# Delta rule and sample attention of a hybrid decoder step: own PSUM banks for key products, no identity copies, key tiles reordered inside the transpose

## The chip, the core and the metric

One core of a Trainium2 chip runs the whole step. The metric is device time in microseconds, the median of the runs shown. Besides these times there is one profiled execution, whose trace is read below.

## The reference

One inference step of a two-layer decoder trunk for 256 prompt tokens and 8 samples of 4 new tokens, model width 1024, all in fp32. Layer 0 projects to a forgetting attention (8 heads of 64) and a gated delta rule (4 heads, 128 by 128), then runs a mixture of 32 experts; layer 1 is a chunked gated MLP and again the experts. Two pieces matter here. The samples attend to 1024 past tokens each, held in pages of 128 tokens:

```python
c_past = jnp.cumsum(logf_past.astype(jnp.float32), axis=1)
c_new = c_past[:, -1:] + jnp.cumsum(logf, axis=1)
cq = jnp.swapaxes(c_new, 1, 2)
s_past = jnp.einsum('nqhd,nkhd->nhqk', q, k_past).astype(jnp.float32) * scale
s_past = s_past + cq[..., :, None] - jnp.swapaxes(c_past, 1, 2)[:, :, None, :]
```

and the delta rule needs, per chunk, two key products with a decay and the inverse of a unit lower triangular matrix:

```python
decay = jnp.exp(jnp.where(incl, gc[..., :, None] - gc[..., None, :], -jnp.inf))
a_mat = jnp.where(strict, jnp.einsum('...id,...jd->...ij', kb, kc) * decay, 0.0)
t_mat = lax.linalg.triangular_solve(a_mat, eye, left_side=True, lower=True, unit_diagonal=True)
w_v = jnp.einsum('...ij,...je->...ie', t_mat, vb)
qk = jnp.where(incl, jnp.einsum('...id,...jd->...ij', qc, kc) * decay, 0.0)
```

## The kernel before

The program is written out by hand for each engine: five instruction streams with semaphores between them. Each engine works strictly in the order of its own stream, so what stands behind a waiting instruction waits too. TensorE writes to PSUM, eight banks of 128x512 floats, called `ps[:, bank, :]`; VectorE (DVE) and ScalarE (ACT) bring results from there to SBUF. An fp32 matmul is two instructions in the trace, a transpose is one.

Tokens come in three tiles, `TOK`: 128 and 128 prompt tokens, and the 32 sample tokens.

Sample attention (L912 to L1007). The 8 samples go in two groups of four (`grp`). In each group, keys come in eight batches of four tiles; a batch is one page of each of the four samples. SyncE loads a batch into one of four buffers `kbuf` with four DMAs (`k_batch`, L537), each after a register load of the page's number; from the fifth batch on it waits until the batch four before has been transposed. A page lies in SBUF so that a partition holds one quarter of each of 32 groups of four tokens. `k_transpose(n)` (L912) makes the 128x512 tile n, four transposes against the identity `ident`, into one of five banks (`kt_bank`). Its columns come in the order (32 rows a, 4 samples b), and `k_tile` on ScalarE (L1650, even tiles) and on VectorE (L2007, odd tiles) copies the tile to `kpT` with the order turned to (b, a). `kpT` holds one batch. `k_scores(t)` (L926) multiplies the queries `qz` with it, 16 matmuls of which four run side by side in strips of 32 columns of the array. TensorE issues, per batch: the scores of batch t-1 after the second tile of batch t, as tiles are transposed two ahead. Copies of a batch wait for `kpage_free`, which the scores of the batch before it raise. Between the groups stand the softmax, the transposes of the probabilities and their product with the values (L980 to L1007). POOL loads the values (L691). `past_sums` (L841), earlier, adds up forget gates: its matmuls at L850 read the mask `ut` with a rearranged moving operand, those at L853 read ones in plain order.

Delta rule. `gg`, the gates, are summed by matmuls (L1016 into banks 3 to 5, L1021 and L1022 into bank 6), copied out in small pieces (L2056, `dl_cols`), and VectorE forms decays `dDT` with 12 operations (L2064), which ScalarE exponentiates. TensorE computes for each token tile i the products key by key (w = 0) and key by query (w = 1) into banks 0 and 1 (L1032), the same banks for every tile, so tile i waits until VectorE has multiplied tile i-1 with its decay (L2080, for the sample tile also L2077). VectorE then fills `dT` and `dTT` with copies of the identity (L2084, L2085), six in all.

The inverse (L1039 on TensorE, L2096 on VectorE) has seven levels for the prompt tiles and two for the sample tile. `inv_m(l)` masks `dLT` for the level (L2092). Per level and tile: U = M T (L1046, bank `inv_ps(i, 0)`), VectorE multiplies with beta into `dU` (L2101), then two products with U (L1053 for `dT`, L1055 for its transpose `dTT`), which VectorE subtracts (L2110, L2112). Semaphores: `dl_mt`, `dl_u_ps`, `dl_u`, `dl_t_ps`, `dl_t`.

What follows is the state, the output projection, the experts and layer 1. Weights come through a ring of slots that SyncE refills when TensorE has used one (L441).

Of the kernel before, what the change touches and what calls it, by code (L numbers as in the profile page):

```python
# [7 lines left out]
ALU = mybir.AluOpType  # L8
# [3 lines left out]
P = 128  # L12
# [8 lines left out]
NPAIR = HA // 2  # L21
# [53 lines left out]
def build(nc, t):  # L75

    ctx = ExitStack()
    with ctx:
# [319 lines left out]
        def inv_ps(i, w):  # L398

            m = TOK[i][1]  # L400
            if i < 2:
                return ps[:, 2 * w + i, :].rearrange("p (h c) -> p h c", h=HB)
            return ps[0:m, 6 + (w > 0), (w == 2) * P:(w == 2) * P + HB * m].rearrange("p (h c) -> p h c", h=HB)

        def kt_bank(n):

            return 3 + (n % 5 if n < 32 else n % 2 if n < 36 else (n - 36) % 5)
# [298 lines left out]
        def _(pe):  # L706
# [205 lines left out]
            def k_transpose(n):  # L912
                t = n // 4
                if n % 4 == 0:
                    pe.wait_ge(s_k[t % 4], 64 * (t // 4 + 1))
                if kt_before(n) >= 0:
                    pe.wait_ge((s.kt_act, s.kt_dve)[kt_before(n) % 2], kt_before(n) // 2 + 1)
                for c in range(NPAIR):
                    last = tr(ps[:, kt_bank(n), P * c:P * (c + 1)], kbuf[t % 4][:, n % 4, P * c:P * (c + 1)], ident[:, :])  # L919
                last.then_inc(s.kt_ps, 1)  # L920
# [106 lines left out]
            for i, (r0, m) in enumerate(TOK):  # L1027
                if i:
                    pe.wait_ge(s.dl_kk, 2 * i)
                for w in range(2):  # L1030
                    for h in range(HB):
                        last = mm(ps[0:m, w, P * h:P * h + m], cv[:, 4 + h, r0:r0 + m],  # L1032
                                  cv[:, (4 if w == 0 else 0) + h, r0:r0 + m], start=True, stop=True)
                last.then_inc(s.dl_kk_ps, 1)
# [4 lines left out]
            for l in range(7):  # L1039
                for i in inv_tiles(l):  # L1040
                    pe.wait_ge(s.dl_mt, inv_no(l, i))
                    pe.wait_ge(s.dl_t, 1 + (2 * inv_no(l - 1, i) if l else 0))
                    u = inv_ps(i, 0)
                    m = TOK[i][1]
                    for h in range(HB):
                        last = mm(u[:, h, :], dMT[0:m, i, h, 0:m], dT[0:m, i, h, 0:m], start=True, stop=True)  # L1046
                    last.then_inc(s.dl_u_ps, 1)
                for i in inv_tiles(l):
                    m = TOK[i][1]
                    pe.wait_ge(s.dl_u, inv_no(l, i))  # L1050
                    for h in range(HB):
                        if l < 6:
                            mm(inv_ps(i, 1)[:, h, :], dTT[0:m, i, h, 0:m], dU[0:m, i, h, 0:m], start=True, stop=True)  # L1053
                    for h in range(HB):
                        last = mm(inv_ps(i, 2)[:, h, :], dU[0:m, i, h, 0:m], dTT[0:m, i, h, 0:m],  # L1055
                                  start=True, stop=True)
                    last.then_inc(s.dl_t_ps, 1)

            pe.wait_ge(s.dl_scaled, 2)
            pe.wait_ge(s.dl_t, 3 + 2 * inv_no(5, 1))  # L1060
            for i, (r0, m) in enumerate(TOK):
# [448 lines left out]
        def _(act):  # L1510
# [139 lines left out]
            def k_tile(m):  # L1650
                act.wait_ge(s.kt_ps, m + 1)
                if m >= 4 and m % 4 == 0:
                    act.wait_ge(s.kpage_free, m // 4)
                A_(kpT[:, m % 4].rearrange("p c (b a) -> p c a b", b=4),  # L1654
                   ps[:, kt_bank(m), :].rearrange("p (c a b) -> p c a b", c=NPAIR, b=4), ACT.Copy).then_inc(s.kt_act, 1)

# [200 lines left out]
        def _(dve):  # L1857
# [149 lines left out]
            def k_tile(m):  # L2007
                dve.wait_ge(s.kt_ps, m + 1)
                if m >= 4 and m % 4 == 1:
                    dve.wait_ge(s.kpage_free, m // 4)  # L2010
                V.tensor_copy(kpT[:, m % 4].rearrange("p c (b a) -> p c a b", b=4),  # L2011
                              ps[:, kt_bank(m), :].rearrange("p (c a b) -> p c a b", c=NPAIR, b=4)).then_inc(s.kt_dve, 1)

# [55 lines left out]
            for i in range(3):  # L2069
# [3 lines left out]
                for w, dst in ((0, dLT), (1, dQK)):  # L2073
                    src = ps[0:m, w, :].rearrange("p (h c) -> p h c", h=HB)[:, :, 0:m]
                    if i == 2 and w:
# [5 lines left out]
            dve.wait_ge(s.dl_kk, 6)  # L2081
            idb = bc(ident[:, :].rearrange("p (o c) -> p o c", o=1), [P, HB, P])
            for i in range(3):
                ch(V.tensor_copy(dT[:, i], idb))  # L2084
                last = V.tensor_copy(dTT[:, i], idb)  # L2085
            last.then_inc(s.dl_t, 1)
            dve.wait_ge(s.dl_t, 1)

# [8 lines left out]
            for l in range(7):  # L2097
# [8 lines left out]
                for i in inv_tiles(l):  # L2106
                    m = TOK[i][1]
                    dve.wait_ge(s.dl_t_ps, inv_no(l, i))
                    if l < 6:
# [3 lines left out]
                        .then_inc(s.dl_t, 1)  # L2113
            dve.wait_ge(s.dl_t, 3 + 2 * inv_no(5, 1))

# [402 lines left out]
```

## Time and profile before

| | us |
|---|---|
| median of three runs | 1143.77 |
| lowest, highest | 1142.59, 1146.39 |
| profiled execution | 1149.0 |
| its span in the trace | 1147.4 |
| TensorE busy in it | 1049.6 (91%) |
| VectorE busy | 428.2 (37%) |
| ScalarE busy | 237.1 (21%) |

The profiled execution is above the three timed runs, and its span is 1.6 us shorter than its time. Instructions are named by the line of the kernel that issues them. PE is TensorE's matmul, PEld its weight load. A number in brackets behind a row is the idle time of the engine before it and who ended it. Matmuls overlap, so the duration of one is longer than the time from one start to the next.

### The profile page before, as it was taken

The numbers are of one execution on the slowest core, as the hardware profiler recorded it, in microseconds if no ns is written. First come the engines' busy times: TensorE is split into PE (matmuls) and PEld (weight loads), VectorE is DVE, ScalarE is ACT, GpSimd is POOL, SyncE is SP. The second block draws the span as 40 slices with busy tenths as digits, with TensorE's granted clock in tenths as the row PEclk, the third lists the DMA queues.
The fourth block names the chain that finished last, engine by engine and source line by source line (L and its number), as shares of the span: only waits on it lengthen the run. The fifth ranks groups of instructions, "written<-read, shape, count | busy, mean of one in ns | idle before, by whom it ended". The sixth has DMA issues, their size and how long they took to land.

```text
span 1147.4 us, 17840 instructions
## 1 busy us (share of the span) xinstructions
PE 1049.6 (91%) x6712; PEld 608.2 (53%) x6712; DVE 428.2 (37%) x1099; ACT 237.1 (21%) x503; POOL 88.7 (8%) x199
## 2 busy tenths in 40 slices
PE   8999998897698999999897999999999999989796
PEld 7877666654598436544343444444444654534341
DVE  2633253533585433534252420125001435333334
ACT  3321124633400113111000031131100421100002
POOL 6333041032000000000000000000000000000000
PEclk9899998998799989999898999999999999989999
DMA  9661174785910158899999995325333869999994
GB/s 291 177 187 40 38 237 141 208 292 201 326 41 1 63 187 346 350 421 420 421 420 418 406 304 183 115 82 220 119 110 110 368 268 421 420 421 421 419 420 166
DMA packets 86862, 292.61 MB, mean 255 GB/s; under 512 B 15971, under 2 KB 52379, under 8 KB 57806
## 3 DMA queue, kind: packets, MB, share of 16 engines
q1 hardware_dynamic: 72308, 267.63, 60.9%
q0 software_dynamic: 5152, 17.05, 4.8%
q10 hardware_dynamic: 9306, 6.67, 1.9%
q8 instruction: 57, 0.93, 0.3%
q14 instruction: 39, 0.32, 0.1%
HBM read 286.17 MB, written 5.16 MB: 254 GB/s over the span
## 4 chain that ended last, share of the span: by engine, by line
PE 75%; DMA 12%; DVE 7%; ACT 3%; issue 2%; SPq 1%; ACTq 0%; DVEq 0%
DMA arena<-in_moe_w_up 11%; PE ps L1400 10%; PE ps L799 10%; PE ps L1221 10%; PE ps L1207 8%; PE ps L1490 4%; PE ps L1254 3%; PE ps L1271 2%; PE ps L746 2%; PE ps L737 1%; PE ps L765 1%; PE ps L996 1%; PE ps L1393 1%; PE ps L932 1%; PE ps L919 1%
## 5 line engine op out<-in xcount | busy, mean ns | idle before, releaser
L1207 PE MATMUL ps<-lvl,htok 128*128 128x128 f32 (+3 forms) x768 | 138.8, 310 | 7.7 <-DVE x L2317 7.7
L1221 PE MATMUL ps<-arena,hT 128*32 128x512 f32 x1024 | 124.8, 635 | 21.9 <-DMA arena<-in_moe_w_up 21.9
L1207 PEld LDWEIGHTS ps<-lvl,htok 128*128 128x128 f32 (+1 forms) x768 | 104.9, 187 | 49.5 <-issue 16.5
L799 PE MATMUL ps<-hT,arena 128*128 128x288 f32 x448 | 114.2, 417 | 0.0
L1400 PE MATMUL ps<-arena,hT 128*128 128x512 f32 x256 | 112.7, 601 | 0.0
L799 PEld LDWEIGHTS ps<-hT,arena 128*128 128x128 f32 x448 | 86.8, 195 | 26.7 <-issue 1.7
L1221 PEld LDWEIGHTS ps<-arena,hT 128*32 128x32 f32 x1024 | 34.0, 116 | 97.3 <-issue 95.4
L1400 PEld LDWEIGHTS ps<-arena,hT 128*128 128x128 f32 x256 | 48.9, 192 | 60.8 <-issue 60.8
L1271 PE MATMUL ps<-arena 128*128 128x512 f32 x128 | 63.1, 618 | 4.4 <-DVE x L2311 4.4
L2303 DVE TENSOR_SCALAR hT<-ps,nw 128x128 f32<-128x128 f32 (+1 forms) x64 | 22.7, 355 | 106.3 <-PE ps L1207 106.1
L1254 PE MATMUL ps<-arena 128*32 128x512 f32 x512 | 58.2, 595 | 1.3 <-ACT arena L1757 1.3
L1490 PE MATMUL ps<-arena 128*128 128x512 f32 x112 | 51.8, 605 | 0.0
L1745 ACT ACTIVATE hT<-ps,nw 128x128 f32<-128x128 f32 (+1 forms) x64 | 23.7, 371 | 133.0 <-PE ps L1207 133.0
L2011 DVE COPY arena<-ps 128x512 f32<-128x512 f32 x32 | 33.1, 1105 | 33.8 <-PE ps L932 27.7
L919 PE MATMUL ps<-ident,arena 128*128 128x128 f32 x256 | 37.9, 302 | 6.6 <-DMA arena<-in_cache_k 5.2
L691 POOL DMA_DIRECT2D arena<-in_cache_v x64 | 33.9, 529 | 121.9 <-issue 68.8
L1654 ACT ACTIVATE arena<-ps 128x512 f32<-128x512 f32 x32 | 33.3, 1155 | 45.2 <-PE ps L932 40.7
L1271 PEld LDWEIGHTS ps<-arena 128*128 128x128 f32 x128 | 21.6, 188 | 39.2 <-DVE x L2311 17.3
L2317 DVE TENSOR_TENSOR x<-x,ps 128x512 f32<-128x512 f32 x64 | 41.1, 684 | 3.1 <-PE ps L1271 2.6
L674 POOL DMA_DIRECT2D lfp<-in_cache_logf x64 | 34.3, 536 | 57.7 <-issue 57.7
L919 PEld LDWEIGHTS ps<-ident,arena 128*128 128x128 f32 x256 | 31.1, 153 | 12.2 <-DMA arena<-in_cache_k 6.1
L2375 DVE COPY arena<-ps 128x512 f32<-128x512 f32 x16 | 11.1, 692 | 70.3 <-PE ps L1254 70.3
(450 smaller groups left out, 1236.1 us busy)
## 6 DMA issues: line engine op xcount, KB each, us to landing
arena<-in_moe_w_gate SPq DMA_DIRECT2D x64, 1024.0 KB, 18.7
arena<-in_moe_w_up SPq DMA_DIRECT2D x64, 1024.0 KB, 20.0
arena<-in_moe_w_down SPq DMA_DIRECT2D x64, 1024.0 KB, 21.1
arena<-in_cache_k SPq DMA_DIRECT2D x64, 256.0 KB, 3.3
arena<-in_cache_v POOLq DMA_DIRECT2D x64, 256.0 KB, 3.8
arena<-in_w_in_odd SPq DMA_DIRECT2D x16, 1024.0 KB, 10.1
arena<-in_w_in_even SPq DMA_DIRECT2D x14, 1024.0 KB, 8.5
arena<-in_w_out_odd SPq DMA_DIRECT2D x8, 1024.0 KB, 7.0
```

What stands on the lines that cost most here:

```text
L674: pool.dma_start(lfp[:, grp, pg, bass.ds(bl * 8, 8)], cl[bass.ds(page, 1)].rearrange("a r h -> r (a h)")).then_inc(s.bias_pages, 16)
L691: pool.dma_start(vquad[gi:P:4, qd, bl].rearrange("p j c -> p (j c)"), cvp[bass.ds(page, 1)].rearrange("a (p j) h d -> (a p) (j h d)", j=4))\
L799: last = mm(ps[:, c % 4, 0:T], w[:, k, P * (c % 2):P * (c % 2 + 1)], hT[:, k, :], start=k == 0, stop=k == KD - 1)
L919: last = tr(ps[:, kt_bank(n), P * c:P * (c + 1)], kbuf[t % 4][:, n % 4, P * c:P * (c + 1)], ident[:, :])
L1207: last = mm(ps[:, row_bank(k), 0:w], htok[0:m, i, P * k:P * (k + 1)], pl[0:m, i, 0:w], start=i == 0, stop=i == 2)
L1221: last = mm(ps[EC * j:EC * (j + 1), q % 2, :], xgT[q % 2][:, k, EC * j:EC * (j + 1)], ring[:, sl:sl + 2, DE * k:DE * (k + 1)], start=k == ...
L1254: last = mm(ps[EC * j:EC * (j + 1), 3 + hf, :], avT[:, q % 2, f, EC * j:EC * (j + 1)], w[:, f, 512 * hf:512 * (hf + 1)], start=f == 0, sto ...
L1271: mm(ps[:, row_bank(j), :], pwT[:, q % 2, P * i:P * (i + 1)], ysb[:, 512 * hf:512 * (hf + 1)], start=True, stop=True).then_inc(s.o_ps, 1)
L1400: last = mm(ps[:, bank, :], hT[:, k, P * i:P * (i + 1)], ring[:, oslot(2 * n):oslot(2 * n) + 2, QC * k:QC * (k + 1)], start=k == 0, stop=k ...
L1490: mm(ps[:, b, :], uT[:, c, P * (b // 2):P * (b // 2 + 1)], w[:, e, 512 * (b % 2):512 * (b % 2 + 1)], start=c == 0, stop=False)
L1654: A_(kpT[:, m % 4].rearrange("p c (b a) -> p c a b", b=4), ps[:, kt_bank(m), :].rearrange("p (c a b) -> p c a b", c=NPAIR, b=4), ACT.Copy) ...
L2317: V.tensor_tensor(xs, xs, ps[:, row_bank(j), :], ALU.add).then_inc(s.xadd, 1)
```

## The change

Three edits. In sample attention the transposes read the identity in the order (b, a), `ident.rearrange("p (a b) -> p b a", b=4)`, so that the tile in PSUM already has the order that `kpT` wants, and both `k_tile` copy it without a rearrangement. In the delta rule a helper `kk_ps` gives each token tile banks of its own for its key products: 0 and 1, 2 and 7, and bank 6 for the sample tile; the wait for `dl_kk` between tiles goes, and the sample tile waits for `dl_cols` instead. The identity copies go: at level 0 the matmuls take `ident` where they took `dT` and `dTT`, the product for `dT` (L1053) is left out, and VectorE writes `dT` = I - `dU` and `dTT` = I minus the product in PSUM.

```diff
+        def kk_ps(i, w):
+            m = TOK[i][1]
+            b, o = ((0, 0), (1, 0))[w] if i == 0 else ((2, 0), (7, 0))[w] if i == 1 else (6, P * (w + 1))
+            return ps[0:m, b, o:o + HB * m].rearrange("p (h c) -> p h c", h=HB)
@@ k_transpose
-                    last = tr(ps[:, kt_bank(n), P * c:P * (c + 1)], kbuf[t % 4][:, n % 4, P * c:P * (c + 1)], ident[:, :])
+                    last = tr(ps[:, kt_bank(n), P * c:P * (c + 1)], kbuf[t % 4][:, n % 4, P * c:P * (c + 1)],
+                              ident.rearrange("p (a b) -> p b a", b=4))
@@ TensorE, key products
             for i, (r0, m) in enumerate(TOK):
-                if i:
-                    pe.wait_ge(s.dl_kk, 2 * i)
+                if i == 2:
+                    pe.wait_ge(s.dl_cols, 1)
                 for w in range(2):
                     for h in range(HB):
-                        last = mm(ps[0:m, w, P * h:P * h + m], cv[:, 4 + h, r0:r0 + m],
+                        last = mm(kk_ps(i, w)[:, h, :], cv[:, 4 + h, r0:r0 + m],
                                   cv[:, (4 if w == 0 else 0) + h, r0:r0 + m], start=True, stop=True)
@@ TensorE, inverse
                     pe.wait_ge(s.dl_mt, inv_no(l, i))
-                    pe.wait_ge(s.dl_t, 1 + (2 * inv_no(l - 1, i) if l else 0))
+                    if l:
+                        pe.wait_ge(s.dl_t, 2 * inv_no(l - 1, i))
                     for h in range(HB):
-                        last = mm(u[:, h, :], dMT[0:m, i, h, 0:m], dT[0:m, i, h, 0:m], start=True, stop=True)
+                        last = mm(u[:, h, :], dMT[0:m, i, h, 0:m], dT[0:m, i, h, 0:m] if l else ident[0:m, 0:m],
+                                  start=True, stop=True)
...
-                        if l < 6:
+                        if 0 < l < 6:
                             mm(inv_ps(i, 1)[:, h, :], dTT[0:m, i, h, 0:m], dU[0:m, i, h, 0:m], start=True, stop=True)
                     for h in range(HB):
-                        last = mm(inv_ps(i, 2)[:, h, :], dU[0:m, i, h, 0:m], dTT[0:m, i, h, 0:m],
+                        last = mm(inv_ps(i, 2)[:, h, :], dU[0:m, i, h, 0:m], dTT[0:m, i, h, 0:m] if l else ident[0:m, 0:m],
@@ ScalarE, k_tile
-                A_(kpT[:, m % 4].rearrange("p c (b a) -> p c a b", b=4),
-                   ps[:, kt_bank(m), :].rearrange("p (c a b) -> p c a b", c=NPAIR, b=4), ACT.Copy).then_inc(s.kt_act, 1)
+                A_(kpT[:, m % 4].rearrange("p c t -> p (c t)"), ps[:, kt_bank(m), :], ACT.Copy).then_inc(s.kt_act, 1)
@@ VectorE, k_tile
-                V.tensor_copy(kpT[:, m % 4].rearrange("p c (b a) -> p c a b", b=4),
-                              ps[:, kt_bank(m), :].rearrange("p (c a b) -> p c a b", c=NPAIR, b=4)).then_inc(s.kt_dve, 1)
+                V.tensor_copy(kpT[:, m % 4].rearrange("p c t -> p (c t)"), ps[:, kt_bank(m), :]).then_inc(s.kt_dve, 1)
@@ VectorE, key products and inverse
-            idb = bc(ident[:, :].rearrange("p (o c) -> p o c", o=1), [P, HB, P])
-            for i in range(3):
-                ch(V.tensor_copy(dT[:, i], idb))
-                last = V.tensor_copy(dTT[:, i], idb)
-            last.then_inc(s.dl_t, 1)
-            dve.wait_ge(s.dl_t, 1)
+
+            def idb(m):
+                return bc(ident[0:m, 0:m].rearrange("p (o c) -> p o c", o=1), [m, HB, m])
...
+                    if l == 0:
+                        dve.wait_ge(s.dl_u, inv_no(0, i))
+                        V.tensor_tensor(dT[0:m, i, :, 0:m], idb(m), dU[0:m, i, :, 0:m], ALU.subtract).then_inc(s.dl_t, 1)
+                        dve.wait_ge(s.dl_t_ps, inv_no(0, i))
+                        V.tensor_tensor(dTT[0:m, i, :, 0:m], idb(m), inv_ps(i, 2), ALU.subtract).then_inc(s.dl_t, 1)
+                        continue
```

## Rows read from the trace of the kernel before

**Rows 1.** The page's slices: GB/s moved in each of 40 slices of 28.7 us.

```profile
GB/s 291 177 187 40 38 237 141 208 292 201 326 41 1 63 187 346 350 421 420 421 420 418 406 304 183 115 82 220 119 110 110 368 268 421 420 421 421 419 420 166
```

**Rows 2.** Chain of waits, experts of layer 0: start us, us, what.

```profile
540.29 20.39 DMA arena<-in_moe_w_up
```

**Rows 3.** Timeline, one batch: start us, us, engine line, form, count [idle before, ended by].

```profile
204.15 1.08 PE L932 MATMUL ps<-arena 128*32 128x128 f32 x32 [0.36 <-DVE arena L2011]
...
205.16 2.08 PE L919 MATMUL ps<-ident,arena 128*128 128x128 f32 x16
205.35 2.12 ACT L1654 ACTIVATE arena<-ps 128x512 f32<-128x512 f32 x2 [1.35 <-PE ps L932]
...
207.60 1.08 PE L932 MATMUL ps<-arena 128*32 128x128 f32 x32 [0.36 <-ACT arena L1654]
```

**Rows 4.** Instructions of L850 and L853: ns min/median/max, first and last start.

```profile
L850 PE MATMUL ps<-cum,lfp x32: 387/406/425, 168.9 to 175.0; 128*32 128x128 f32 x32
...
L853 PE MATMUL ps<-cum,arena x28: 270/281/295, 169.3 to 175.3; 128*32 128x128 f32 x28
```

**Rows 5.** Timeline of TensorE in `past_sums`, second group.

```profile
174.07 0.87 PE L850 MATMUL ps<-cum,lfp 128*32 128x128 f32 x9
174.52 0.42 PE L853 MATMUL ps<-cum,arena 128*32 128x128 f32 x6
```

**Rows 6.** Timeline of TensorE, sample attention: scores and transposes.

```profile
197.27 1.08 PE L932 MATMUL ps<-arena 128*32 128x128 f32 x32
...
221.52 1.08 PE L932 MATMUL ps<-arena 128*32 128x128 f32 x32 [1.27 <-ACT arena L1654]
...
228.03 1.97 PE L919 MATMUL ps<-ident,arena 128*128 128x128 f32 x8 [0.40 <-ACT arena L1654]
...
245.25 2.04 PE L919 MATMUL ps<-ident,arena 128*128 128x128 f32 x16
...
267.68 1.09 PE L919 MATMUL ps<-ident,arena 128*128 128x128 f32 x8 [2.97 <-DMA arena<-in_cache_k]
...
273.50 1.08 PE L932 MATMUL ps<-arena 128*32 128x128 f32 x32 [1.21 <-DVE arena L2011]
```

**Rows 7.** The page's costliest groups: form, count | busy us, mean ns | idle before.

```profile
L1271 PE MATMUL ps<-arena 128*128 128x512 f32 x128 | 63.1, 618 | 4.4 <-DVE x L2311 4.4
L1254 PE MATMUL ps<-arena 128*32 128x512 f32 x512 | 58.2, 595 | 1.3 <-ACT arena L1757 1.3
...
L2375 DVE COPY arena<-ps 128x512 f32<-128x512 f32 x16 | 11.1, 692 | 70.3 <-PE ps L1254 70.3
L1762 ACT ACTIVATE arena<-ps 128x512 f32<-128x512 f32 x16 | 9.6, 597 | 53.1 <-PE ps L1254 53.1
```

**Rows 8.** Timeline of SyncE's queue, key loads in group 0.

```profile
205.03 14.37 SPq L549 DMA_DIRECT2D arena<-in_cache_k  x12
```

**Rows 9.** Timeline, key products and identity copies of the delta rule.

```profile
296.78 2.05 PE L1032 MATMUL ps<-arena 128*128 128x128 f32 x16
...
300.46 1.27 DVE L2080 TENSOR_TENSOR arena<-ps,arena 128x512 f32<-128x512 f32 x2
...
301.78 2.56 PE L1032 MATMUL ps<-arena 128*128 128x128 f32 x16 [2.95 <-DVE arena L2080]
...
306.83 0.28 DVE L2080 TENSOR_TENSOR arena<-ps,arena 32x128 f32<-32x128 f32 x1 [1.16 <-PE ps L1032]
...
307.82 0.43 DVE L2084 COPY arena<-ident 128x512 f32<-128x512 f32 x1
...
310.34 1.48 DVE L2092 TENSOR_TENSOR arena<-arena,lvl 128x512 f32<-128x512 f32 x3
```

**Rows 10.** Timeline of VectorE, level 0 of the inverse and level 1's start.

```profile
315.88 1.47 DVE L2092 TENSOR_TENSOR arena<-arena,lvl 128x512 f32<-128x512 f32 x3
...
321.71 0.69 DVE L2101 TENSOR_TENSOR arena<-ps,sm 128x512 f32<-128x512 f32 x1
```

**Rows 11.** Windows: us, busy us (and count) per engine, granted clock, DMA share, GB/s.

```profile
310.00:313.40 3.40, 2.11 (x10) 2.14 (x11) 1.82 (x5) 1.62 (x5) 0.00 (x0) 0.50 1.02 424
```

More of the change, by code:

```diff
@@ L1059, in _ @@
             pe.wait_ge(s.dl_scaled, 2)
-            pe.wait_ge(s.dl_t, 3 + 2 * inv_no(5, 1))
+            pe.wait_ge(s.dl_t, 2 + 2 * inv_no(5, 1))
             for i, (r0, m) in enumerate(TOK):
@@ L2073, in _ @@
                 for w, dst in ((0, dLT), (1, dQK)):
-                    src = ps[0:m, w, :].rearrange("p (h c) -> p h c", h=HB)[:, :, 0:m]
+                    src = kk_ps(i, w)
                     if i == 2 and w:
@@ L2113, in _ @@
                         .then_inc(s.dl_t, 1)
-            dve.wait_ge(s.dl_t, 3 + 2 * inv_no(5, 1))
+            dve.wait_ge(s.dl_t, 2 + 2 * inv_no(5, 1))
             for i in range(2):
```

## The prediction

> **What bounds the kernel now.** Read first the throughput row of the page, then the chain of waits, then the timeline of the two stages that the change touches. The chain is mostly TensorE's; inside the expert layers it also names the weight transfers, some 20 us at a time in slices at 420 GB/s [rows 1, 2]. Those stretches are fed by slots that TensorE frees, and between 344 and 373 us (the thirteenth slice of 40) the queues move 1 GB/s, because everything allowed has landed and only the output projection frees more [rows 1]. So whatever the two stages before 365 us gain or lose moves all that follows, transfers included; I take the passage as 1 to 1.
>
> In **sample attention** (190 to 275 us) a batch is four key tiles: 16 transposes, four copies of 512 columns (two on ScalarE, two on VectorE), 32 score matmuls. The SBUF tile of copied keys holds one batch, so the copies of batch t wait for the scores of t-1, and the scores of t wait for the copies. In steady state the rows show just this ring: scores at 204.15 and 207.60, so 3.45 us a batch: 2.12 us for two copies, 1.08 us for the scores, 0.25 us of hand-over. TensorE idles 0.36 of it; freed of the copies it would need 3.05 to 3.1 us [rows 3].
>
> In the **delta rule** (297 to 321 us) TensorE and VectorE take turns: key products of token tile 0 at 296.78, tile 1 not before 301.78, since all share two banks, then six copies of the identity from 307.82, then the mask products at 310.34, on which the first matmuls of the inversion wait [rows 9].
>
> **The copies** become contiguous reads and writes. The same shape copied straight takes 0.692 us on VectorE and 0.597 on ScalarE, against 1.05 and 1.06 now [rows 3, 7]. Alone this gives at most 0.36 us a batch, since TensorE is next. It gives less over a group: batches come from SyncE, whose queue needs 14.37 us for 12 loads, the last of them issued 13.9 us after the first: 1.26 each, 5.0 us for the four of a batch [rows 8], slower than TensorE eats them. Four buffers cover this, but at 267.68 the transposes have waited 2.97 us for keys that no faster copy brings sooner [rows 6].
>
> **The transposes** keep their number, but their moving operand, the identity, is now read in steps of four floats. No transpose here does that; the nearest row is the matmul of L850, which reads a 128x128 mask in exactly this order (inner index in steps of four). It lasts 406 ns at the median where L853, same shape and stationary width, contiguous, lasts 281 [rows 4]. An fp32 matmul is two instructions and these run in four column strips side by side: eight L850 instructions, two per strip, pass between 174.07 and the first L853 at 174.52, so 0.22 us each; contiguous transposes pass in 0.11 (16 in 2.08 us, 0.27 of it the tail of the last, some 0.05 a tile lost at waits) [rows 3, 5]. That is half the rate. The unknown: L850 runs four strips at once, a transpose one. Four strips cost contiguous reads nothing (595 against 618 ns for 512 columns) [rows 7], so I read the price as that of one stream and take 0.22. Bounds: 0.11 (the strips pay together what one alone wouldn't) and 0.22 at full clock. At half clock a contiguous transpose already takes 0.213 (eight in 1.97 us against 1.09) [rows 6]; I take no increase there, bound 0.43.
>
> The Trainium skill, Advanced Engine Details and Errata, section SBUF Cachelines, says that SBUF lines are 16 bytes and that fewer than two hits on a line costs rate; a step of four floats hits each line once. It speaks against this part of the change, and the trace's 406 against 281 ns agrees; by it the sum is the one below.
>
> Now **batch by batch**. TensorE needs 16 x 0.22 = 3.5, with the scores and gap of 1.1: 4.6 us a batch. Copies end 0.7 to 0.8 after their transpose and never last. Group 0: tiles 0 to 3 run at half clock, unchanged. Scores 0 move from 197.27 to 198.1 (eight transposes of 0.22 for 0.11). Scores 6 follow six batches later at 225.7, scores 7 after two more tiles (1.0 + 1.75) and one copy (0.8) at 229.3, against 221.52 [rows 6]: **+7.8**. Keys: in 4.6 us TensorE eats a batch, in 5.0 SyncE issues one, and four are there at the start, so over a group of eight the lead of four batches shrinks by under 2 us: no wait. Group 1: the first two tiles at half clock; tile 38 starts at 245.25 as now (all counted from the group's own start). Five batches of 4.6 bring tile 58 to 268.3, scores 14 to 271.9, and two tiles and a copy later scores 15 to 275.5, against 273.50 [rows 6]: **+2.0**. It is little because the waits for keys (2.97 us at 267.68) and the half clock behind them are absorbed: tile 60 is wanted at 270.0, and its keys, there at 267.7 now, are issued 0.7 later. The second tile pairs between groups lie under softmax or at half clock: 0. Sum of the stage **+9.8**, bounds -0.9 (no price) and +16.6 (32 transposes at half clock 0.213 dearer too).
>
> **Own banks** for the key products. Tile 1 follows tile 0 at 298.8, tile 2 at 300.9 (16 in 2.05); its new wait is for the small copies out of bank 6, which VectorE makes before its decay operations, with nothing late behind it. VectorE is next: it can't start before 300.46, when its 12 decay operations are over, and then runs 1.27 for tile 0, as much for tile 1, and 1.0 for tile 2 (306.83 to the first copy at 307.82), ending at 304.0 instead of 307.8 [rows 9]: -3.8. **No identity copies:** -2.5 (307.82 to 310.34). Mask product and inversion then start 6.3 earlier. **Level 0** loses its 24 matmuls of L1053, and T is formed from U in SBUF. By rows VectorE orders it: its mask products end at 317.35 (315.88 + 1.47), then four operations of about 0.65 and two for the small tile, of 0.27 by their size (a quarter of the columns, bounds 0.16 and 0.4), end at 320.5; now they end where the next level's first product with beta starts, at 321.71 [rows 10]: -1.2. The added operation reads SBUF only and costs as much as the one it replaces. Matmuls against the identity have the same shape as against T: 0. Sum **-7.5**. The clock: TensorE idles between the small tile's products and this inversion in both kernels, and now starts it at the lower of its two levels (0.50, 1.2 GHz) [rows 11]; its 24 first matmul instructions then go in up to half the time. I take 0; as an estimate from half of some 4 us of matmuls, less what VectorE needs anyway, the bound is -2.7. The gain can fail by 1 if hand-overs I count as hidden show.
>
> **Sum:** +9.8 - 7.5 = +2.3. The profiled execution took 1149.0 us around a span of 1147.4, and the median of the three runs is 1143.77, so its 5 us above them belong to that execution; the difference is laid on the median: **1146.1 us**. Its own range, with both parts 1.5 to 2 off: 1143 to 1149.
>
> **Rivals.**
> A. *A step of four is free for a transpose.* For: no row has a single strip read so; against: L850. Then group 0 runs at 3.05 a batch until tile 28, which waits for keys as it does now; after it only the shorter last copy counts, -0.5; group 1 alike up to 267.68, -0.4. With -7.5: -8.4, 1135.4, down to 1133 if the clock helps. Chance 0.22. The Trainium skill, SBUF — State Buffer, section Door 1, can be read this way: it calls a stride of 4 fp32 still free. By that sentence the time is rival A's.
> B. *A middle price*, 0.165 us: 3.7 a batch. Scores 7 at 223.2 (+1.7); group 1 stays under the key supply (+0.4). With -7.5: -5.4, 1138.4. Chance 0.08.
> C. *The step doubles the price at half clock as well:* tiles 0 to 3 and 34 to 37 (32 transposes) take 0.43 for 0.213, and every key wait that lets the clock fall costs double. It decides if these 32 add over 1 us; in full +6.8: 1152.9. For: the price may be counted in TensorE's cycles; against: the rate of 0.22 looks like that of the memory. Chance 0.10.
> D. *The delta part doesn't pay:* VectorE's order hides the banks and only the copies go, -2.5 to -4: 1149.6 to 1151.1. Against: rows give VectorE's work 3.8 us of holes. Chance 0.05.
> The forecast keeps 0.55.
>
> **Chances.** A measurement of this kernel can tell about 0.3%, 3.4 us. Faster than 1140.3: A and B, 0.30. Slower than 1147.2: C, D and 0.12 of the forecast's own range: 0.27. Same: the rest of the forecast, 0.43. Range 8 in 10: 1134.5 to 1150.5, which leaves out the fast end of A and the far part of C and D.
>
> **What would show it.** In the changed profile: the transposes of keys at about 400 ns instead of 273, score blocks 4.6 us apart, copies of 0.69 and 0.60 us, no wait for cache_k in either group; scores 15 start near 283.3 (273.50 + 9.8). Delta: key products of tiles 0 to 2 in one run of about 5 us, the first mask product 7.3 us after the first key product, not 13.6, and level 1 about 1.2 nearer to it. If the transposes still last 273 ns and the batches are 3.05 apart, A holds; if the eight transposes at half clock take nearly 3.7 us, C.

## The result and the profile after

The changed kernel takes **1148.4 us** (median of 14 executions, 1145.13 to 1149.93), the kernel before 1144.42 (14 executions, 1138.32 to 1147.82). The ratio is 1.0039, 95% interval 1.0022 to 1.0055: 4.5 us slower, between 2.5 and 6.3. The forecast was 1146.1, +2.3. Here and below, a difference in us is the measured ratio applied to the median before. The ratio isn't that of the two medians, which differ by 4.0 here.

The two profiled executions seem to say the opposite, a span of 1146.3 us after and 1147.4 before. That isn't a contradiction: a trace is one execution, and the kernel before varies by 9.5 us. Its second trace below (e7) has a span of 1138.3, the second one of the changed kernel (e11) 1146.4. Of the first pair of traces, the attention stage is 15.5 us longer after and the delta stage 8.1 shorter, together +7.4. The rest goes the other way: 4.0 us ahead of the first transpose, 1.6 between the inversion and the output projection, 3.3 from there to the router, and 0.4 back behind it. All that follows compares stretches between two landmarks within each trace, and takes totals from the timed runs.

**Sample attention.** Timeline of TensorE after, group 0 (start us, us, engine line, form, count, [idle before, ended by]); a batch is 16 transposes (L924, was L919) and 32 score matmuls (L938, was L932):

```profile
189.84 3.78 PE L949 MATMUL ps<-arena 32*128 32x512 f32 x4
...
194.66 2.07 PE L924 MATMUL ps<-ident,arena 128*128 128x128 f32 x8
196.66 1.94 PE L938 MATMUL ps<-arena 128*32 128x128 f32 x32
...
207.18 1.08 PE L938 MATMUL ps<-arena 128*32 128x128 f32 x32
208.19 3.88 PE L924 MATMUL ps<-ident,arena 128*128 128x128 f32 x16
212.01 1.08 PE L938 MATMUL ps<-arena 128*32 128x128 f32 x32
...
230.39 1.08 PE L938 MATMUL ps<-arena 128*32 128x128 f32 x32 [0.88 <-DVE arena L2018]
```

The scores are 4.83 us apart (207.18 to 212.01) where they were 3.45 [rows 3], and no bracket stands behind them: the ring of copies no longer holds TensorE, TensorE holds everything else. VectorE shows it from the other side. Its copies now last 0.69 us and not 1.05, and it sits idle before each. One wait is ended by the scores that free `kpT`, the next by the transposes (timeline of VectorE after, same stretch):

```profile
208.40 0.69 DVE L2018 COPY arena<-ps 128x512 f32<-128x512 f32 x1 [2.26 <-PE ps L938]
210.27 0.69 DVE L2018 COPY arena<-ps 128x512 f32<-128x512 f32 x1 [1.18 <-PE ps L924]
```

The transposes one by one (instructions of L924 after: ns min/median/max, first and last start), and of L919 before, the same view:

```profile
L924 PE MATMUL ps<-ident,arena x256: 388/409/474, 186.1 to 283.8; 128*128 128x128 f32 x128
```

```profile
L919 PE MATMUL ps<-ident,arena x256: 272/273/476, 190.0 to 271.9; 128*128 128x128 f32 x128
```

The median goes from 273 to 409 ns; the maximum stays where it was (476, 474). The stepped transposes start 0.23 us apart, within a tile and from one tile to the next, where contiguous ones start 0.109 apart. At the lower clock, tile 4 and 5 after still start 0.23 apart, and contiguous ones 0.213. Group 1 runs at the same pace, from tile 38 at 253.17 to scores 15 at 285.04, 31.87 us where it took 28.25 [rows 6]. Among the waits of TensorE in the stage after (waited for: us in total, times, longest) none is for keys:

```profile
PE ps L992 <- ACT arena L1669: 2.9, 4, 1.6
PE ps L938 <- DVE arena L2018: 1.8, 2, 0.9
PE ps L924 <- DVE hT L2006: 0.9, 1, 0.9
```

**Delta rule.** Timeline after, key products (L1038), their readers on VectorE, the mask products (L2095), level 0's first matmuls (L1053), its last operations and level 1's beta product (L2104):

```profile
308.32 4.46 PE L1038 MATMUL ps<-arena 128*128 128x128 f32 x48
...
312.00 2.66 DVE L2086 TENSOR_TENSOR arena<-ps,arena 128x512 f32<-128x512 f32 x5
...
315.38 1.48 DVE L2095 TENSOR_TENSOR arena<-arena,lvl 128x512 f32<-128x512 f32 x3
...
316.22 4.31 PE L1053 MATMUL ps<-ident,arena 128*128 128x128 f32 x24 [3.44 <-DVE arena L2095]
...
325.01 0.67 DVE L2104 TENSOR_TENSOR arena<-ps,sm 128x512 f32<-128x512 f32 x1
```

Three tiles of key products are one run of 4.46 us; VectorE goes from its decay operations to the mask products without a hole of over 0.1 us. The first mask product comes 7.06 us after the first key product, where it took 13.56 [rows 9]. But the 24 matmuls of L1053 still take 4.31 us, at a granted clock of 0.50 (windows after: us, busy us and count of PE, PEld, DVE, ACT, POOL, granted clock, DMA share, GB/s):

```profile
308.30:311.30 3.00, 3.00 (x29) 2.98 (x27) 2.77 (x15) 1.06 (x3) 0.00 (x0) 1.00 1.02 416
314.80:321.60 6.80, 5.38 (x29) 5.12 (x30) 4.29 (x11) 6.80 (x25) 0.00 (x0) 0.50 1.05 313
```

**Behind both** nothing changed in kind. From the router's first matmul (L1167 before) to the end all traces of this case lie between 718.8 and 722.5 us, whatever came ahead: the expert layers pass the shift on, as the forecast took it. From the output projection (first L746) to the router the trace of before needs 48.64 us, that of after 45.36, and so does e7's of before: part of why the two spans mislead.

### The profile page after: what moved, and what is told of

Read it like the earlier page. It is cut to its first block, busy times and chain, and to the rows that moved or that the text cites. A ratio compares the mean times of both kernels' runs of the same rounds, so it can differ in the third digit from the quotient of the medians.

```text
span 1146.3 us, 17784 instructions
## 1 busy us (share of the span) xinstructions
PE 1065.6 (93%) x6688; PEld 610.3 (53%) x6688; DVE 414.0 (36%) x1093; ACT 223.0 (19%) x503; POOL 88.8 (8%) x199
## 4 chain that ended last, share of the span: by engine, by line
PE 79%; DMA 10%; DVE 7%; ACT 2%; issue 1%; SPq 0%; ACTq 0%; DVEq 0%
PE ps L1408 10%; PE ps L1229 10%; PE ps L804 10%; DMA arena<-in_moe_w_up 9%; PE ps L1215 8%; PE ps L924 5%; PE ps L1498 4%; PE ps L1262 3%; PE ps L1279 3%; PE ps L751 2%; PE ps L938 2%; PE ps L742 1%; PE ps L1002 1%; PE ps L1401 1%; PE ps L770 1%
## 5 line engine op out<-in xcount | busy, mean ns | idle before, releaser
L1215 PEld LDWEIGHTS ps<-lvl,htok 128*128 128x128 f32 (+1 forms) x768 | 104.9, 187 | 49.5 <-issue 16.5
L924 PE MATMUL ps<-ident,arena 128*128 128x128 f32 x256 | 62.7, 411 | 0.9 <-DVE hT L2006 0.9
L924 PEld LDWEIGHTS ps<-ident,arena 128*128 128x128 f32 x256 | 39.4, 160 | 19.1 <-issue 3.1
L2018 DVE COPY arena<-ps 128x512 f32<-128x512 f32 x32 | 22.1, 692 | 61.0 <-PE ps L938 38.1
L2384 DVE COPY arena<-ps 128x512 f32<-128x512 f32 x16 | 11.1, 692 | 70.4 <-PE ps L1262 70.4
L1759 ACT ACTIVATE lfp<-ps 128x256 f32<-128x256 f32 x16 | 6.1, 384 | 144.7 <-PE ps L1229 144.7
## 6 DMA issues: line engine op xcount, KB each, us to landing
arena<-in_moe_w_gate SPq DMA_DIRECT2D x64, 1024.0 KB, 18.8
```

Of the source, the lines that this page charges most:

```text
L1215: last = mm(ps[:, row_bank(k), 0:w], htok[0:m, i, P * k:P * (k + 1)], pl[0:m, i, 0:w], start=i == 0, stop=i == 2)
```

## The experiments

The stages are measured between the same landmarks in every trace, in us:

| stretch | before | e7: before, again | after | e11: after, again | e1 attention | e2 delta | e3 stored | e5 banks | e6 no identity | e8 kept busy | e9 stored, no delta | e10 |
|---|---|---|---|---|---|---|---|---|---|---|---|---|
| A: first transpose to scores 0 | 7.25 | 5.39 | 10.61 | 8.26 | 10.64 | 10.30 | 5.39 | 7.20 | 5.39 | 10.30 | 7.40 | 8.32 |
| B: to scores 7 | 24.25 | 24.47 | 33.73 | 33.74 | 33.31 | 25.07 | 24.85 | 24.64 | 24.65 | 25.10 | 25.58 | 33.73 |
| C: to tile 38 | 23.73 | 23.60 | 22.78 | 22.77 | 23.08 | 23.47 | 23.15 | 23.50 | 23.64 | 20.63 | 23.07 | 22.77 |
| D: to scores 15 | 28.25 | 26.70 | 31.87 | 31.87 | 31.82 | 29.03 | 26.33 | 28.46 | 26.05 | 26.50 | 25.52 | 31.87 |
| E: gates to mask product | 17.74 | 18.24 | 11.24 | 11.85 | 16.86 | 11.24 | 11.25 | 13.76 | 15.50 | 16.87 | 17.90 | 11.88 |
| F: to level 1's beta product | 11.37 | 10.88 | 9.64 | 7.90 | 10.38 | 7.90 | 7.90 | 11.45 | 9.64 | 8.84 | 11.20 | 9.32 |

**e1, e2: each part alone.** e1 is the kernel before with the diff's attention edits (the transposes' operand and both copies), e2 the one with all its other edits.

> The attention edit alone (strided identity, straight copies), the delta rule as before. Theory 1, the strided read of the identity costs each transpose 0.23 us for 0.11 and the two edits add up: the delta part is worth 7.5 to 8.2 us, so this kernel is 12 to 13 us slower than the one before (ratio 1.0105 to 1.0115), batches 4.8 us apart. Theory 2, the trace of the changed kernel shows one execution with a long stretch at the lower clock and the delta part is worth only 4 to 5 us: this kernel is 8 to 9.5 us slower (1.007 to 1.0085).

> The delta edits alone (own banks, no identity copies, shorter level 0), the attention as before. Theory 1: 7.5 to 8.2 us faster (ratio 0.9928 to 0.9935); in the trace the first mask product comes 7.1 us after the first key product instead of 13.6, level 1 another 1.2 to 1.7 nearer. Theory 2: 4 to 5 us faster (0.9956 to 0.9965), because the matmuls of the inversion run longer at the lower clock once their wait is gone.

e1: 1159.86 against 1145.23 us, ratio 1.0142 (1.0110 to 1.0174), **+16.3 us** (12.6 to 19.9). e2: 1131.99 against 1145.23, ratio 0.9891 (0.9862 to 0.9920), **-12.5 us** (-15.8 to -9.2). Each part has the sign that was expected, and each is larger than any theory had it. Their sum, +3.8, agrees with the 4.5 of the whole; that the parts don't disturb each other is shown only to some 5 us, by the two intervals. In e2 the same 24 matmuls that took 4.31 us after take 2.39, because TensorE is granted full clock for them. Timeline of e2, and its windows:

```profile
299.67 4.46 PE L1037 MATMUL ps<-arena 128*128 128x128 f32 x48
...
306.73 1.48 DVE L2096 TENSOR_TENSOR arena<-arena,lvl 128x512 f32<-128x512 f32 x3
...
307.57 2.39 PE L1052 MATMUL ps<-ident,arena 128*128 128x128 f32 x24 [3.44 <-DVE arena L2096]
...
314.63 0.67 DVE L2105 TENSOR_TENSOR arena<-ps,sm 128x512 f32<-128x512 f32 x1
```

```profile
303.40:307.50 4.10, 0.73 (x17) 0.58 (x16) 4.02 (x12) 4.10 (x15) 0.00 (x0) 1.00 1.04 317
307.50:313.00 5.50, 4.73 (x48) 4.37 (x48) 4.77 (x10) 5.50 (x20) 0.00 (x0) 1.00 1.06 328
```

The idle time in front of L1052 is 3.44 us in e2 and in the changed kernel alike; the clock behind it isn't. e11, the changed kernel again, has 7.90 in stretch F, as e2 has. So stretch F comes at either clock with the same program.

**e3: the same order from a stored copy.** If the price is the step and nothing else, an identity that already lies in the wanted order removes it and keeps the straight copies.

```diff
+        identp = sb("identp", [P, P])
...
+            ch(V.tensor_copy(identp[:, :], ident.rearrange("p (a b) -> p b a", b=4)))
...
-                              ident.rearrange("p (a b) -> p b a", b=4))
+                              identp[:, :])
```

> Both edits, but the reordered identity is written once to SBUF by VectorE, long before the attention, and the transposes read it contiguous. Nothing is left out. Theory 1: transposes pass in 0.109 us again, about 273 ns each, batches 3.03 to 3.1 apart where keys are there; the attention gains 0.9 us against before, waits for keys at tiles 28, 56 and 60 stay, and with the delta part the kernel is 8.4 to 9.1 us faster than before (0.992 to 0.9927). Rival: the transposes are slow for another reason than the step (the reordered result, the banks that fill faster), then batches stay 4.8 apart and the kernel 4 to 5 us slower than before.

1130.6 us, ratio to before 0.9887 (0.9859 to 0.9915): **-12.9 us** (-16.1 to -9.7), faster than both kernels of this case. Timeline of TensorE in e3:

```profile
195.37 1.08 PE L939 MATMUL ps<-arena 128*32 128x128 f32 x32
196.38 1.97 PE L925 MATMUL ps<-identp,arena 128*128 128x128 f32 x16
198.35 1.08 PE L939 MATMUL ps<-arena 128*32 128x128 f32 x32
...
208.64 1.09 PE L925 MATMUL ps<-identp,arena 128*128 128x128 f32 x8 [2.23 <-DMA arena<-in_cache_k]
```

The first two scores are 2.98 us apart, with the same operand values in the same order: the whole of the 1.85 us between this and 4.83 is the address step. The one copy that makes it takes 0.27 us on VectorE, at 121.6, long before it is wanted. The whole kernel gains more than the 8.4 to 9.1 us expected; next to e2, which has the same delta part and was timed with it (-12.5), the stored order adds 0.4, which is nothing by these intervals. And the keys now come last, 2.23 us in that row and 6.7 in all, by the waits of TensorE in e3 from 184 to 300 us (waited for: us in total, times, longest):

```profile
PE ps L925 <- DMA arena<-in_cache_k: 6.7, 4, 3.4
```

**e4: other steps.** The changed kernel with another step in each batch. It leaves out the right order of the keys, and was executed once (1142.87 us), so only its trace counts.

```diff
-                              ident.rearrange("p (a b) -> p b a", b=4))
+                              ident.rearrange("p (a b) -> p b a", b=(1, 2, 4, 8, 16, 32, 64, 128)[t % 8]))
```

> The changed kernel with another step in the identity's read for each batch of a group: 1, 2, 4, 8, 16, 32, 64, 128 columns for batches 0 to 7 (128 is one column after the other again), so the scores get keys in a wrong order and the attention's output is wrong except in batch 2. It measures the price of a step by itself. Theory 1 (the price is one line of 16 bytes per element): steps 1, 2 and 128 pass in 0.109 to 0.12 us, 4 to 64 all in 0.23, the same at either clock. Rival (the price grows with the distance): 8 to 64 cost more than 4, and 2 lies between 0.11 and 0.23.

Timeline of TensorE in e4; TensorE transposes two tiles ahead of the scores, so each row of 16 holds two tiles of one step and two of the next: 2 and 4, 4 and 8, 8 and 16, 16 and 32, 32 and 64, 64 and 128:

```profile
199.56 2.96 PE L924 MATMUL ps<-ident,arena 128*128 128x128 f32 x16
...
203.46 3.92 PE L924 MATMUL ps<-ident,arena 128*128 128x128 f32 x16
...
208.32 3.82 PE L924 MATMUL ps<-ident,arena 128*128 128x128 f32 x16
...
213.08 3.73 PE L924 MATMUL ps<-ident,arena 128*128 128x128 f32 x16
...
217.75 3.08 PE L924 MATMUL ps<-ident,arena 128*128 128x128 f32 x16
...
221.77 2.18 PE L924 MATMUL ps<-ident,arena 128*128 128x128 f32 x16
```

Only the rows with a step of 2, 64 or 128 in them are short. Instruction by instruction, at full clock (group 0):

| step, floats | 1 | 2 | 4 | 8 | 16 | 32 | 64 | 128 |
|---|---|---|---|---|---|---|---|---|
| start to start, us | 0.109 | 0.113 | 0.230 | 0.235 | 0.220 | 0.224 | 0.136 | 0.109 |
| median of one, ns | 273 | 274 | 409 | 414 | 397 | 400 | 300 | 272 |

(Step 128 is contiguous again; step 64 alternates between two places 256 bytes apart and so comes back to each at every second element.) The price isn't proportional to the step: it is there in full from four floats and nearly absent at two. So the rival falls; of the theory, 64 fails (0.136 where it had 0.23). That 0.23 is the same at either clock shows in the trace after, not in this one. Steps 1 and 128 read `ident` itself at 0.109, so it isn't a matter of which of the two tiles is read. The rows look as if something of 16 bytes were fetched once for each run of elements in it; that this is the mechanism is not shown beyond them. The Trainium skill, Advanced Engine Details and Errata, section SBUF Cachelines, says that fewer than two hits on a 16-byte line cost rate. The trace agrees: step 2 has two hits on each line and keeps 0.113, step 4 has one and takes 0.230. The Trainium skill, SBUF — State Buffer, section Door 1, can be read as giving four fp32 of stride for free. For this operand the measurement decides against that reading: 0.230 us against 0.109.

**e5, e6: the delta part taken apart.** e5 is the kernel before with `kk_ps` and its wait alone, e6 the one without identity copies and with the short level 0 alone.

> Own banks for the key products alone; identity copies, level 0 and attention as before. Theory 1 (the delta part is worth what VectorE's order gives, plus the clock that TensorE keeps): 3.8 us of removed waits, up to 2.4 more if level 0 of the inversion then runs at the full clock; 4 to 6 us faster (ratio 0.9948 to 0.9965). Rival (the banks carry most of the 12.5 us that the delta edits gave together, because only they close the holes on TensorE): 8 us or more faster (below 0.993).

> No identity copies and the shorter level 0 alone; key products share two banks as before. Theory 1: 2.5 us of copies and 1.2 to 1.7 of level 0, 3.7 to 5 us faster with what the clock adds (0.9956 to 0.9968). Rival (banks carry most): 3 us or less.

e5: 1139.62 against 1142.53 us, ratio 0.9971 (0.9945 to 0.9996), -3.3 us. e6: 1137.65, ratio 0.9958 (0.9930 to 0.9987), -4.8 us. e5 gains less than the 4 to 6 us expected, though its interval (0.5 to 6.3) holds them, and its rival of 8 falls; e6 is in its range, and its rival of 3 or less isn't excluded (1.5 to 8.0). From the gates to the first matmul behind the inversion (L1063 before) the traces give 64.35 in both of before, 60.46 in e5 and in e6, and 54.47 in e2: -3.9, -3.9, and together -9.9. The two are worth 7.8 as work. The other 2.1 are in e2's execution and not in having both edits, since the six traces that have both take 54.47, 54.48, 55.07, 55.79, 56.21 and 56.53 (e2, e3, e11, e4, after, e10). Stretch F shows where most of it lies: 9.64 in e6 and after, 7.90 in e2, e3 and e11, with the 24 matmuls at 4.31 and at 2.39 us. That is the clock.

**e7, e11: the two kernels again,** with no edit, for the spread between traces.

> The kernel before once more, for a second trace. Its first trace was of an execution of 1149.0 us, 4.6 above the median of its other runs. Theory (the difference lies in stretches at the lower clock whose place changes from run to run): this trace differs from the first one only in such stretches and is 2 to 5 us shorter; batches still 3.44 apart, 13.6 us from the first key product to the first mask product. Rival: some stage of the kernel itself was slow in the first trace, and the terms read from it are off.

> The changed kernel once more, for a second trace. Theory: 4.82 us a batch again, 33.5 us from scores 0 to scores 7, 31.8 us from tile 38 to scores 15; the 10.6 us in front of scores 0 and the 9.6 us of level 0 can come out shorter by the clock. Rival: the batches differ from run to run as well.

e7: 1139.91 us, e11: 1148.1. e7 differs from the first trace by more than expected (9.1 us in time where 2 to 5 was said), and its first mask product comes 14.05 us after the first key product, not 13.56; its batches are 3.41 to 3.47 apart, as before. Stretch A is 7.25 and 5.39 before, 10.61 and 8.26 after; D before 28.25 and 26.70. B and D of the changed kernel are the same to 0.01, as expected. In these four traces, B and D repeat where TensorE isn't idle; where it waits, the lower clock comes and goes.

**e8: the delta rule kept busy.** The kernel before with matmuls nobody reads after each tile's key products, so that TensorE isn't idle in front of level 0. No work is removed.

```diff
                 last.then_inc(s.dl_kk_ps, 1)
+                spin(7, (6, 2, 9)[i])
```

> The kernel before, with matmuls of no use written to the idle bank 7 after each token tile's key products (6, 2 and 9 of 256 columns), so that TensorE does not idle while it waits for VectorE. It removes no work and no wait. Theory 1 (part of the delta gain is the clock): level 0 runs at the full clock, its first 24 matmul instructions in 2.4 us instead of 4.3, and the kernel is 1.5 to 3 us faster than before (0.9974 to 0.9987). Rival (the clock does not matter there, VectorE orders level 0): no difference, or slower by the useless matmuls where they outlast a wait, at most 1 us.

1140.34 against 1142.53 us, ratio 0.9970 (0.9942 to 0.9998): **-3.4 us** (-6.6 to -0.2), about as much as e5 gains by removing waits, and only just clear of nothing. The trace has the same 3.4 in its stage: 60.95 us from the gates to the matmul behind the inversion, for 64.35 in both traces of before. Timeline of TensorE in e8 (L737 is `spin`, L1047 the products of level 0) and windows of e8 and of before:

```profile
302.53 4.15 PE L737 MATMUL ps<-cum,ident 128*128 128x256 f32 x18
307.11 2.39 PE L1047 MATMUL ps<-arena 128*128 128x128 f32 x24 [0.42 <-DVE arena L2093]
```

```profile
307.00:313.00 6.00, 5.89 (x56) 5.76 (x56) 4.89 (x10) 1.33 (x4) 0.00 (x0) 1.00 1.01 422
```

```profile
311.00:317.00 6.00, 5.71 (x31) 5.46 (x32) 3.43 (x8) 0.65 (x2) 0.00 (x0) 0.52 1.02 426
```

In six busy microseconds it passes 56 matmul records where the kernel before passes 31. So what a wait of TensorE costs here is the wait and, in some executions, the clock behind it. e2 and e3 fill nothing, and had the full clock behind a gap of 3.44 us in the one trace that each has. The length of the gap alone doesn't decide it: e6 had the lower clock behind a shorter one.

```profile
301.21 4.31 PE L1047 MATMUL ps<-ident,arena 128*128 128x128 f32 x24 [1.88 <-DVE arena L2091]
```

**e9: stored order, delta rule as before.** What the straight copies are worth by themselves.

> The stored reordered identity and the straight copies alone, delta rule as before: what is left of the attention edit without its step. Theory (the copies are not what holds the attention back once they take 0.69 and 0.60 us: TensorE's 3.03 us a batch and the key supply are): 0.5 to 1.5 us faster than before (ratio 0.9987 to 0.9996), groups of eight batches 24.2 us from scores 0 to scores 7, waits for keys at tiles 28, 56 and 60. Rival (faster copies are worth what they take off the ring, 0.4 us for each of 16 batches): 5 us or more (below 0.9957).

1142.41 against 1143.26 us, ratio 0.9981 (0.9956 to 1.0007): -2.2 us (-5.0 to +0.8), an interval that includes none; the rival of 5 us or more is just outside it. TensorE needs about 3 us a batch where the ring took 3.45, and then the keys come last. By the waits of TensorE from 184 to 300 us, before and in e9:

```profile
PE ps L919 <- DMA arena<-in_cache_k: 5.2, 4, 3.0
```

```profile
PE ps L920 <- DMA arena<-in_cache_k: 6.5, 5, 2.5
```

The trace shows no gain in the eight batches of group 0 at all: stretch B takes 25.58 us, where 24.2 was expected and before has 24.25 and 24.47. A wait for keys in it is followed by scores at the lower clock (1.94 us for 1.08).

**e10: only the first batch contiguous.** Stretch A was 10.61 in the changed kernel and 10.64 in e1, against 7.25 before. Does the stepped first batch cause it? (`identp` is the stored copy of e3.)

```diff
-                              ident.rearrange("p (a b) -> p b a", b=4))
+                              identp[:, :] if t == 0 else ident.rearrange("p (a b) -> p b a", b=4))
```

> The changed kernel, but the first batch reads the stored identity; the other 15 keep the step. Both traces with the step had the lower clock from the first batch to scores 0 and took 10.6 us there, the kernels without it 5.4, 5.4, 7.2, 7.3, 10.3 and 10.3. Theory (chance of the run): this one can have it too, and is as slow as the changed kernel within 1 us. Rival (the step itself holds the clock down there): 5.4 us in the trace from the first transpose to scores 0, and 3 to 5 us faster than the changed kernel (ratio to before 0.9995 to 1.001).

1148.03 against 1143.26 us, ratio 1.0031 (1.0006 to 1.0057), as for the changed kernel; its interval touches the rival's, and the trace decides. Stretch A is 8.32, and 8.26 in e11 with the first batch stepped; it is 10.30 in e2 and in e8, whose transposes are contiguous. So 10 us come without any step, and the step of the first batch isn't needed for them. What moves A most is the clock: in the trace after, the four matmuls of L949 take 3.78 us, in e4 1.98.

A second question stays open: whether the step of the next eight transposes brings the lower clock. In e10 and e11 the clock had come back for L950 and L949 (2.25 and 2.00 us) and fell again during the eight stepped transposes, with TensorE never idle. Timeline of TensorE in e10 and two windows, one ahead of 198.2 us and one behind it; then the same place in e9, where the eight are contiguous:

```profile
197.04 2.04 PE L925 MATMUL ps<-ident,arena 128*128 128x128 f32 x8
199.01 1.93 PE L939 MATMUL ps<-arena 128*32 128x128 f32 x32
```

```profile
194.90:198.20 3.30, 3.30 (x15) 2.03 (x14) 0.17 (x1) 0.00 (x0) 0.00 (x0) 1.00 0.48 129
198.30:201.60 3.30, 3.30 (x39) 2.38 (x38) 0.53 (x1) 0.54 (x1) 0.00 (x0) 0.50 0.56 184
```

```profile
196.59 1.10 PE L920 MATMUL ps<-identp,arena 128*128 128x128 f32 x8
197.62 1.08 PE L934 MATMUL ps<-arena 128*32 128x128 f32 x32
```

All four traces with these eight stepped by four have scores 0 at the lower clock (1.55 to 1.94 us). Of the nine others only e2 and e8 have, where it hadn't come back since the first batch. Further on, in B and D, the stepped batches kept the full clock. No run here separates this from chance.

## Why the prediction came out as it did

The time lies in the range, in the forecast's own range of 1143 to 1149 too, and the likeliest mechanism was the right one. By the chances the case is on a border: a change within 0.3% had the largest, 0.43, and 0.39% (0.22 to 0.55) was measured, just on the slower side, which had 0.27. Both terms of the sum were too small, in opposite directions, and so the total missed by only 2.2: +9.8 and -7.5 were forecast, +16.3 and -12.5 are measured on each part alone. That these misses of 6.5 and 5.0 cancelled is luck.

**The step of four** was priced at 0.22 us at full clock and at nothing at half clock, from L850 [rows 4, 5]. Measured: 0.230, and at half clock eight in 2.07 us against 1.97 [rows 6]. That a row with four strips at once could price a single strip was the choice the forecast hung on, and it was right. Rivals A and B fall with the first number, C with the second.

**4.6 us a batch** was the first step that failed: it is 4.83. The term for scores and gap was right: 1.01 us for the scores and 0.11 more behind the last transpose, for 1.1. The miss is the rate. From the first to the last of 16 transposes 3.47 us pass, 0.231 each, so 16 take 3.70 where the sum has 3.5. The prediction's own rows gave 0.225 (eight in 0.45 us), which it rounded down to 0.22, and 3.52 to 3.5. Over the ten batches of B and D that run at full clock this is 2.3 us. A rate that is multiplied by 16 and again by 10 must keep its digits.

**Stage by stage** the trace after shows +15.5 between first transpose and scores 15 (98.99 against 83.48) where +9.8 was forecast: A +3.4 for +0.8, B +9.5 for +7.0, C -1.0 for 0, D +3.6 for +2.0. B and D miss by the period, and B by 0.9 more because scores 0 ran at half clock. A is mostly clock, and e11 gives that back: 8.26, which is +1.0, and +13.2 in all against the same trace of before. But the +0.8 of the forecast also rests on that one trace, whose first 16 transposes ran at half clock, where the step costs next to nothing. In e7 they ran at full clock (5.39 for A), and against it A costs 2.9 even in e11: the stepped transposes take as long at either clock, so the price depends on the clock that the contiguous ones had.

**Group 1 absorbs** was half right. The key waits vanished as said, and D costs 3.6 against the one trace the prediction had, but 5.2 against e7, whose D has less low clock (26.70). What counts as absorbed was partly luck of that trace. Against e7 the whole stage costs 18.8, or 16.5 by e11's; against the first trace 15.5 and 13.2. The timed 16.3 of e1 lies among these.

**Own banks**, -3.8 forecast: measured -3.9 in the trace of e5 and -3.3 (-6.3 to -0.5) timed. **Identity copies and level 0**, -3.7 together: -3.9 in the trace of e6, -4.8 (-8.0 to -1.5) timed. The rows of VectorE's order carried both to 0.2 us. In the changed kernel the first mask product moved by 6.5 (6.3 forecast), level 1 by another 1.7 (1.2 forecast); in all -8.2.

**"The clock: I take 0"** was the second step that failed, though not in every execution. In the trace after it came out as taken: 4.31 us for the 24 matmuls, as before. The -2.7 stood in the text as a bound; e2, e3 and e11 show 2.39 us for 4.31 in that place, 1.7 us of stretch F, and e8 shows 3.4 us (0.2 to 6.6) of gain from filling the idle time alone. The reason for 0 (idle time in front in both kernels) didn't hold: with 3.4 us of it left in e2 and e3, and 2.4 in e11, these matmuls ran at full clock. Of the 5.0 us by which the delta part beat its forecast, the traces place 2.4: 0.7 in the two moves above and 1.7 here.

**Rival D** (the delta part doesn't pay) falls: -12.5. That the attention term is larger than the delta term was right, and that decides the sign of the whole.

**Still open.** The four traces with the stepped read take 97.8 us on the mean for the attention stage, the six with the old one 82.9, which is 14.9, and the timed runs of e1 give 16.3 (12.6 to 19.9); they agree, but 1.4 us stay unplaced. e2's trace shows 9.9 less in its stage, the timed runs 12.5 (9.2 to 15.8). The medians alone would put e1 at +14.6 and e2 at -13.2. Whether some 2 us are gained elsewhere in e2, or this is the spread, one trace each can't say. Nor is it settled why the lower clock comes in one execution and not in the next of the same program; the stretches at low clock lie at different places in each trace.

## What to carry to other kernels

When a layout permutation is folded into a TensorE operand, store the permuted operand once and read it contiguously: the same idea cost 16 us as a stepped read, and as a stored one it gained nothing that is clear of the spread (-2.2 us, -5.0 to +0.8). Price a stepped read from any matmul of the kernel that already reads so, per instruction started, and don't round what you multiply. Before you count on a faster copy, look for what comes last once it is gone; here it was the keys. And cost a wait of TensorE twice, once as idle time and once as the matmuls behind it at the lower clock, as a range and not as zero.

## What the runs showed of the hardware

- A 128-column fp32 transpose passes TensorE in 0.109 us with its moving operand contiguous or in steps of two floats, in 0.22 to 0.235 with steps of 4 to 32 floats, and in 0.136 when it alternates between two places 256 bytes apart (e4).
- A transpose with the step of four starts every 0.23 us at either clock; a contiguous one every 0.109 at full and 0.213 at half clock (1.2 GHz). So at half clock the step costs almost nothing, 2.07 against 1.97 us for eight (after, before). The price looks like that of fetching the operand, not like one in TensorE's cycles; no run shows which.
- In e10 and e11 the clock fell while TensorE had no idle time, during eight stepped transposes (granted 1.00, then 0.50).
- Filling TensorE's waits among the key products with matmuls that nobody reads made the kernel 3.4 us faster (0.2 to 6.6, e8).
- Two traces of one unchanged kernel differ by 9.1 us in span (1147.4 and 1138.3), twice the effect that was to be measured (4.5): 2.9 us lie ahead of the first transpose, 3.3 in sample attention, 3.3 between output projection and router, and the rest is small and of both signs.
